# First two projections loaded in quarters and multiplied between the modulation parts, unread products on TensorE, and a last scatter by sample

### What does this kernel compute?

```python
sh1, sc1, g1, sh2, sc2, g2 = jnp.split(cond @ w_mod + b_mod, 6, axis=-1)
h = _rmsnorm(x, norm1_g) * (1 + sc1) + sh1
... = _split_in(h @ w_in + b_in)        # cu, cg, qa, ka, va, qm, km, vm, om, gates
...
x = x + g1 * mix
h = _rmsnorm(x, norm2_g) * (1 + sc2) + sh2
x = x + g2 * _moe(h)
y = _rmsnorm(x, final_g)
```

### What does the change do?

The chunks of the first two projections are loaded in four quarters each, in an order that puts the quarters among the modulation chunks. The order of TensorE's parts changes with it: product (1, 0) now stands between the sum and the use of modulation part 1, and so on. `keep_busy` issues products of a matrix of ones into a PSUM bank that nobody reads then. The last scatter goes sample by sample over all four groups, in place of two groups at a time for both samples. Several semaphores are put together, which leaves the order of work as it was.

```diff
-FIRST_ISSUED = [0, 4, 1, 5, 2, 3]
+FIRST_ISSUED = [(0, None), (4, 0), (1, None), (5, 0), (4, 1), (5, 1), (2, None), (4, 2), (5, 2), (3, None), (4, 3), (5, 3)]
...
-            for c in FIRST_ISSUED:
-                sp.dma_start(ring[:, slot_of(c), :], trunk_w[c]).then_inc(chunk_in[slot_of(c)], 16)
+            for c, part in FIRST_ISSUED:
+                at, n = (0, CHUNK) if part is None else (part * QUARTER, QUARTER)
+                if (c, part) == (C_PROJ[0], 0):
+                    landed = S["first_in"]
+                else:
+                    landed = chunk_in[slot_of(c)] if part in (None, MOD_CHUNKS - 1) else S[f"quarter_in{part}"]
+                sp.dma_start(ring[:, slot_of(c), at:at + n], trunk_w[c, :, at:at + n]).then_inc(landed, 16)
...
             def part_product(i, part, turn=None):
 
-                arrived(pe, C_PROJ[i])
+                if part == MOD_CHUNKS - 1:
+                    arrived(pe, C_PROJ[i])
+                elif i + part == 0:
+                    pe.wait_ge(S["first_in"], 16)
+                else:
+                    pe.wait_ge(S[f"quarter_in{part}"], 32 if part else 16)
...
+            def keep_busy(n):
+
+                for _ in range(n):
+                    pe.matmul(bank[7][:, 0:P], ones[:, :], ones[:, :], start=True, stop=True)
+
             pe.wait_ge(S["ones_made"], 1)
+            keep_busy(14)
             for k in range(KD):
...
             ins.then_inc(S["ssq_split"], 1)
+            keep_busy(4)
             pe.wait_ge(S["ssq_parted"], 1)
             pe.matmul(bank[4][:, TOK:2 * TOK], ones[:, :], ssq_parts, start=True, stop=True).then_inc(S["ssq"], 1)
+            keep_busy(4)
...
             part_turn(0)
+            keep_busy(14)
             part_product(0, 0)
             part_sum(1)
-            part_turn(1)
+            part_product(1, 0, turn=1)
             part_product(0, 1)
-            part_product(1, 0)
             part_sum(2)
             part_product(1, 1, turn=2)
+            part_product(0, 2)
             part_sum(3)
-            part_product(0, 2, turn=3)
-            part_product(1, 2)
+            part_product(1, 2, turn=3)
             for i in range(2):
                 part_product(i, 3).then_inc(S["chunk_used"], 1)
...
-            for pair in range(2):
-                for s in range(2):
-                    if s == 0:
-                        pe.wait_ge(S["y_first"], n_pass)
-                    else:
-                        pe.wait_ge(S["y_kept"], n_pass + 1)
-                    for last in scatter(s, (2 * pair, 2 * pair + 1)):
-                        last.then_inc(S["scattered"], 1)
+            pe.wait_ge(S["y_first"], n_pass)
+            scatter(0)
+            pe.wait_ge(S["y_kept"], n_pass + 1)
+            for last in scatter(1):
+                last.then_inc(S["scattered"], 1)
```

More of the change, by code:

```diff
@@ L39 @@
 CHUNK = 4096
+QUARTER = CHUNK // 4
 RING = 6
@@ L242, in S_ @@
                 S[n] = sem(n)
-        S_("chunk_used x_in par_in gate_in ctx_in last_in2 last_in3 bgu_in router_in bdn_in")
+        S_("quarter_in0 quarter_in1 quarter_in2 first_in chunk_used x_in par_in gate_in ctx_in last_in2 last_in3 bgu_in router_in bdn_in")
         S_("ones_made consts_made pads_made squared ssq ssq_split ssq_parted var root cond_sig cond_ready mod_kept mod_turned "
@@ L247, in hybrid_layer @@
         S_("block_made proj_kept gates_summed gates_kept cg_sig glu_done f_abs f_exp f_log rows_ready w_ready "
-           "km_scaled cols_turned cols_kept em_ready conv_step conv_sum conv_sq conv_sqsum conv_var conv_root "
+           "km_scaled cols_turned cols_kept em_ready conv_step conv_sum conv_sq conv_sqsum "
            "conv_lin conv_sig yc_ready va_turned va_kept v_turned v_kept")
@@ L251, in hybrid_layer @@
         S_("spread decayed keyed ptm_ready summed inter_made inter_kept kw_ready state_made state_kept ns_made "
-           "hm_var hm_root hm_ready hm_turned om_sig ym_ready")
+           "hm_ready hm_turned om_sig ym_ready")
         S_("gate_made merge_made gate_sig merge_read out_made mixed wrs_ready shift_summed brs_ready raw_logits "
@@ L600, in _ @@
             func(sm["em"], sm["cols"][:, 4:8, :], ACT.Exp, scale=-1.0).then_inc(S["em_ready"], 1)
-            act.wait_ge(S["conv_var"], 1)
-            func(rstd[:, :], rstd[:, :], ACT.Sqrt).then_inc(S["conv_root"], 1)
+            act.wait_ge(S["var"], 2)
+            func(rstd[:, :], rstd[:, :], ACT.Sqrt).then_inc(S["root"], 1)
             merge_gate(2)
@@ L638, in _ @@
             merge_gate(9)
-            act.wait_ge(S["hm_var"], 1)
-            func(sm["hvar"], sm["hvar"], ACT.Sqrt).then_inc(S["hm_root"], 1)
+            act.wait_ge(S["var"], 3)
+            func(sm["hvar"], sm["hvar"], ACT.Sqrt).then_inc(S["root"], 1)
             act.dma_start(wrt, w_router).then_inc(S["router_in"], 16)
@@ L662, in _ @@
                 ins.then_inc(S["x2g_made"], 1)
-            act.wait_ge(S["var"], 2)
+            act.wait_ge(S["var"], 4)
             func(rt["rs"], rt["rs"], ACT.Sqrt).then_inc(S["root"], 1)
@@ L710, in _ @@
                 if pair:
-                    act.wait_ge(S["scattered"], 2 * GROUPS)
                     act.wait_ge(S["gained"], 1)
@@ L715, in _ @@
                          accum_out=ss_pairs[:, pair, s:s + 1]).then_inc(S["ssq_tok"], 1)
-            act.wait_ge(S["var"], 3)
+            act.wait_ge(S["var"], 5)
             func(ss, ss, ACT.Sqrt, scale=1.0 / D, bias=eps).then_inc(S["root"], 1)
@@ L905, in _ @@
             dve.wait_ge(S["conv_sqsum"], 1)
-            rstd_from(bank[4][:, TOK:2 * TOK], 4 * P, LN_EPS, "conv_var", "conv_root", 1)
+            rstd_from(bank[4][:, TOK:2 * TOK], 4 * P, LN_EPS, "var", "root", 2)
             link(dve.tensor_tensor(acc, acc, rstd[:, :].unsqueeze(1).to_broadcast([P, 4, TOK]), ALU.mult))
@@ L982, in _ @@
             link(dve.tensor_reduce(sm["hvar"], sq, AX, ALU.add))
-            dve.tensor_scalar(sm["hvar"], sm["hvar"], 1.0 / P, LN_EPS, ALU.mult, ALU.add).then_inc(S["hm_var"], 1)
-            dve.wait_ge(S["hm_root"], 1)
+            dve.tensor_scalar(sm["hvar"], sm["hvar"], 1.0 / P, LN_EPS, ALU.mult, ALU.add).then_inc(S["var"], 1)
+            dve.wait_ge(S["root"], 3)
             link(dve.reciprocal(sm["hvar"], sm["hvar"]))
@@ L1053, in _ @@
                               ).then_inc(S["var"], 1)
-            dve.wait_ge(S["root"], 2)
+            dve.wait_ge(S["root"], 4)
             dve.reciprocal(rt["rs"], rt["rs"]).then_inc(S["rs_made"], 1)
@@ L1179, in _ @@
             dve.wait_ge(S["final_in"], 16)
-            dve.wait_ge(S["scattered"], 2 * GROUPS)
+            dve.wait_ge(S["scattered"], GROUPS)
             def pairs(v):
@@ L1191, in _ @@
             dve.tensor_tensor(ss, ss_pairs[:, 0, :], ss_pairs[:, 1, :], ALU.add).then_inc(S["var"], 1)
-            dve.wait_ge(S["root"], 3)
+            dve.wait_ge(S["root"], 5)
             dve.reciprocal(ss, ss).then_inc(S["rstd_made"], 1)
@@ L1518, in _ @@
             pe.wait_ge(S["pads_made"], 2)
-            pe.wait_ge(S["conv_var"], 1)
+            pe.wait_ge(S["var"], 2)
             pe.wait_ge(S["cols_kept"], 1)
@@ L1677, in turn2, with scatter @@
                 ins.then_inc(S[name], 1)
-            def scatter(s, groups=range(GROUPS)):
+            def scatter(s):
                 out = []
-                for q in groups:
+                for q in range(GROUPS):
                     rows_q = slice(q * SLOTS, (q + 1) * SLOTS)
```

### What does the profiler show before the change?

The page is one execution under the profiler, slowest core; times in us unless marked ns, Lnnn a source line. Parts: engine busy times, 40 slices in busy tenths (PEclk is TensorE's granted clock), DMA queues, the critical chain, the costliest instruction groups (busy, mean ns, idle before and its releaser), DMA issues.

```text
span 1296.5 us, 25658 instructions
## 1 busy us (share of the span) xinstructions
PE 1111.7 (86%) x10254; PEld 568.4 (44%) x10255; DVE 359.9 (28%) x1067; ACT 234.7 (18%) x500; POOL 6.2 (0%) x24
## 2 busy tenths in 40 slices
PE   6999999999999979977996878776796688979795
PEld 4777887888853423322332323222232232323232
DVE  2189224422332212221221222211121122222122
ACT  2231236311141111110110111100010011111012
POOL 1000000000000000000000000000000000000000
PEclk8999999999999989999998999988898898999897
DMA  9999431433769999999999999999999999999996
GB/s 400 422 375 383 145 130 65 147 134 137 308 251 382 430 427 428 428 428 428 429 428 429 429 429 428 428 429 428 429 429 429 429 428 429 429 429 429 429 427 277
DMA packets 35780, 476.30 MB, mean 367 GB/s; under 512 B 3933, under 2 KB 5341, under 8 KB 6911
## 3 DMA queue, kind: packets, MB, share of 16 engines
q1 hardware_dynamic: 34192, 474.18, 87.3%
q10 hardware_dynamic: 1550, 1.58, 0.4%
HBM read 473.65 MB, written 2.10 MB: 367 GB/s over the span
## 4 chain that ended last, share of the span: by engine, by line
PE 53%; DMA 42%; DVE 2%; ACT 1%; issue 1%; SPq 0%; DVEq 0%
DMA big<-in_w_down 31%; PE low L1218 14%; PE bank L1743 14%; DMA big<-in_w_gu 9%; PE bank L1780 7%; PE low L1447 3%; PE bank L1218 2%; PE low L1233 2%; DMA big<-in_trunk_w 1%; PE bank L1705 1%; PE bank L1669 1%; ACT h L469 1%; PE bank L1250 1%; PE bank L1750 1%; PE bank L1675 1%
## 5 line engine op out<-in xcount | busy, mean ns | idle before, releaser
L1743 PE MATMUL bank<-big,h 128*32 128x512 f32 x2816 | 368.3, 649 | 105.1 <-DMA big<-in_w_gu 91.3
L1743 PEld LDWEIGHTS bank<-big,h 128*32 128x32 f32 x2816 | 83.6, 114 | 312.1 <-issue 159.1
L1780 PE MATMUL bank<-big,h 128*32 128x256 f32 x2816 | 179.4, 397 | 38.9 <-DMA big<-in_w_down 30.2
L1218 PE MATMUL low<-h,big 128*128 128x256 f32 x832 | 184.6, 381 | 0.0
L1218 PEld LDWEIGHTS low<-h,big 128*128 128x128 f32 x832 | 156.5, 190 | 24.7 <-issue 3.2
L469 ACT ACTIVATE h<-h 128x256 f32<-128x256 f32 x44 | 18.3, 417 | 719.6 <-DVE h L1165 719.6
L1780 PEld LDWEIGHTS bank<-big,h 128*32 128x32 f32 x2816 | 87.0, 113 | 135.7 <-DMA big<-in_w_down 42.2
L469 ACT ACT_TABLE_LOAD x68 | 87.2, 1283 | 5.0 <-PE bank L1483 1.7
L1176 DVE TENSOR_TENSOR side<-bank,side 128x256 f32<-128x256 f32 x44 | 18.7, 425 | 234.4 <-PE bank L1780 234.4
L1083 DVE TENSOR_SCALAR side<-iota,work 128x32 f32 (+1 forms) x90 | 17.4, 239 | 191.0 <-issue 190.9
L1104 DVE TENSOR_TENSOR h<-bank,h 128x256 f32<-128x256 f32 x45 | 19.1, 425 | 148.1 <-PE bank L1669 148.1
(11 more groups left out here) (275 smaller groups left out, 744.9 us busy)
## 6 DMA issues: line engine op xcount, KB each, us to landing
big<-in_w_gu SPq DMA_DIRECT2D x128, 2048.0 KB, 26.5
big<-in_w_down SPq DMA_DIRECT2D x63, 2048.0 KB, 27.2
big<-in_trunk_w SPq DMA_DIRECT2D x32, 2048.0 KB, 11.9
x<-in_x_t SPq DMA_DIRECT2D x1, 1024.0 KB, 4.8
big<-in_w_down SPq DMA_DIRECT2D x1, 1024.0 KB, 29.7
big<-in_w_down SPq DMA_DIRECT2D x2, 512.0 KB, 31.8
out_y_tok<-x SPq DMA_DIRECT2D x3, 256.0 KB, 2.5
big<-in_c_init_t SPq DMA_DIRECT2D x1, 516.0 KB, 30.4
```

The source lines that it names most:

```text
L1218: ins = pe.matmul(to, w[:, k, b * P:(b + 1) * P], src[:, k, :], start=k == 0, stop=k == KD - 1, skip_group_check=half is not None)
L1743: ins = pe.matmul(up_sum(q), mo["xg"][:, k % 2, k // 2, :], up_weights(expert_slot(e, j), i, q), start=False, stop=k == KD - 1, skip_group ...
L1780: ins = pe.matmul(bank[7][q * SLOTS:(q + 1) * SLOTS, 0:QW], mo["actt"][:, k % 2, k // 2, :], down_weights(expert_slot(e, GU_CHUNKS + j), i ...
```

### What were the times without the change?

| what | value |
|---|---|
| median of three runs | 1298.89 us (1297.87 to 1299.11) |
| profiled execution, its own time | 1298.23 us |
| its span in the trace | 1296.5 us |
| TensorE (PE) busy, share of the span | 86% |
| VectorE (DVE) and ScalarE (ACT) busy | 28% and 18% |
| mean DMA rate over the span | 367 GB/s |
| chain of waits, by engine | PE 53%, DMA 42%, DVE 2%, ACT 1% |
| PE busy, 60 to 350 us | all but 0.6 us |
| DMA share, 140 to 350 us, by stretch | 0.09 to 0.58 |
| DMA rate from 420 us on | about 428 GB/s |

### What was expected?

TensorE was taken to set the end until about 56 us, gains there moving the whole rest forward. 2.7 + 1.9 + 1.8 - 1.8 + 0.7 = 5.3 us at most, taken as 4.7: 1294.2 us, range 1292.2 to 1296.7.

### Faster or slower?

The kernel needs nearly the same time, 0.37% less.

| kernel | median | runs |
|---|---|---|
| before | 1298.89 us | 5, 1297.63 to 1300.07 |
| after | 1293.55 us | 5, 1291.3 to 1295.13 |

The ratio is 0.9963 with a 95% interval of 0.9951 to 0.9975, so the change saves 3.2 to 6.4 us. The profiled execution of after has a span of 1291.8 us, against 1296.5 us.

A forecast was written before the change was run, and what follows sets the result against it.

The forecast's parts named there:

- The idle time between the first product and the next ones: At the start, TensorE's waits for a modulation chunk and the applied turn: about 2.7 us of idle time removed.
- The 0.6 us of waiting for the second modulation chunk: After the first product: the chunk lands at about 18 us, before it is needed, so the 0.6 us wait goes.
- The clock of the first product: First product at the start: 336 ns a pass against 220 ns at full clock, 1.9 us lost and expected back.
- 1.8 us paid for the unread products ahead of it: Ahead of the first real product: 14 unread products take some 3.1 us where 1.3 us was idle.
- The first modulation sum: At the start on TensorE: a faster sum may give 0.7 us.
- 14 unread products take 6 us each time: Part of the slower case: unread products run at half clock; about 1302 us with slower loads, chance of slower 0.04.
- The clock of the second product: The two products after the first: 277 ns a pass against 220 ns at full clock, 1.8 us lost and expected back.
- The last scatter: At the end, leading into ScalarE's squares, 1.25 us on the chain: changes by 0.3 us at most.
- the quarters slow the loads: Part of the slower case: the quarters' smaller rows slow the loads; about 1302 us with half-clock products, chance of slower 0.04.

### Why was the prediction right, and where a step of it missed?

The forecast was 1294.2 us in a range of 1292.2 to 1296.7, and 1293.55 us was measured. The main cause is the new order of the parts with the loads in quarters, which takes away the 2.0 us for which TensorE stood behind the second modulation sum. With the order and the quarters but no unread product the kernel took 1294.57 and 1295.12 us in two sets of runs, ratio 0.9983 each time; quarters in the old order without unread products gave 0.9999, unread products alone 1.0001, the new scatter alone 1.0003. The gain at the start is read below from when TensorE begins the next modulation sum, the first work behind the two projections: at 56.41 us in the profiled execution of the old kernel and at 51.60 us in that of the new one.

- **The idle time between the first product and the next ones: 2.7 us predicted, and right.** In the profile before, TensorE ended the first product at 21.37 us and resumed at 25.98 us, with a sum of 1.96 us between. After, the sum follows the product and the products follow the sum without a gap. The 2.0 us behind the sum go by the order, as product (1, 0) fills the time that the turn of that part takes: from the second modulation sum to the next one behind the projections TensorE took 30.75 us in all six profiled executions with the new order, and 32.74 us in three of four with the old order, one of them with quarters (34.43 us in the fourth). The quarters feed that product: its weights landed at 20.3 us as a quarter and at 26.7 us as a whole chunk in the old kernel, later than the 25.98 us at which that kernel resumed. So the order alone should gain nothing; this is argued from the landings, as the new order with whole loads was not run. The 0.6 us of waiting for the second modulation chunk depends on the execution: whole loads let it land at 20.7, 21.9 and 22.1 us in three of them, quarters at 17.7 to 19.4 us, where about 18 us was predicted.
- **The clock of the first product: 1.9 us to be gained, 1.8 us paid for the unread products ahead of it.** Measured, the product went from 5.38 to 3.62 us and started 1.3 us later. Without those 14 unread products it started 1.75 us earlier than that and took 5.40 us, and the next modulation sum came at 51.63 us against 51.60 us. The time that the full clock gives back there is spent on products that nobody reads.
- **The first modulation sum: 0.7 us predicted, 0.3 us measured.** It takes 1.95 us in place of 2.81, but the opening group of unread products lasts until 7.15 us, and the norm sums behind it start 0.7 us later than before. The forecast had feared that 14 unread products take 6 us each time, at half clock: the opening group did take 6.05 us, the last group of the same size 3.29 us.
- **The clock of the second product: 1.8 us counted as a cost of the old kernel. This is the step that failed.** It was read off one execution, at 8.85 us for 32 passes. Three other kernels with the old order of the parts took 7.16 us for the same passes, with and without unread products, and the next modulation sum then started at 54.73 to 54.95 us in place of 56.41. So of four profiled executions with that order only one had these 1.7 us to be got back. Without them the gain at the start is about 3.2 us (54.73 less 51.52), not 4.8: 2.0 us behind the second modulation sum, and 1.2 us by which that sum starts earlier (20.77 in place of 21.99 us).
- **The last scatter: at most 0.3 us predicted, and right.** The two profiled executions differ there by 0.9 us, but the order of the scatter is not the reason. The old order took 1.38 us at a granted clock of 1.00 and 2.33 us at 0.50; the new one 1.17 us at 1.00 and 2.09 us in an execution where the clock fell to 0.50 in it. Up to the squares that follow, the new order took 0.1 us longer at either clock (1.26 against 1.17 us, 2.21 against 2.12 us). Put into the old kernel alone, the new scatter gave a ratio of 1.0003.

That the sum came out near is in part luck: the term for the second product's clock, which was too large, met a high set of runs of before. These five runs have a median of 1298.89 us, while three larger sets gave 1296.77 to 1296.99 us. In the set with 20 runs of before beside 8 of after the medians lie 3.45 us apart, ratio 0.9975 [0.9963, 0.9987], and with the old scatter put back into the new kernel they lie 3.49 us apart, which agrees with the 3.2 us that the traces show at the start.

How much of it the unread products bring stays open. The kernel without them took 1.6 us longer than with all of them (1295.12 against 1293.52 us) and, in another set, 2.1 us longer than with 22 of the 36 (1294.57 against 1292.49 us); in both pairs the intervals of the ratios overlap. The start explains only part of this: the next modulation sum began at 51.43 and at 53.51 us in two executions without them, and at 51.52 to 52.11 us in three with all of them. The two without them differ mostly by the clock of the first product (3.71 and 5.40 us), and by a wait of 0.57 us for the first modulation chunk. More is lost later, in the first expert pass, more than 350 us behind the last unread product: up to its next stage that pass took 8.0 and 10.1 us without unread products and 5.9 to 7.6 us in four executions with all or most of them, by the granted clock, and 5.9 us in all four executions with the old order, three of them without unread products. No run shows why the clock falls there in some executions, or that the unread products have a part in it.

The forecast had also feared that the quarters slow the loads. This was seen and counted for little: from 10 to 20 us the changed kernel moved 0.5 MB less (367 and 395 GB/s, against 426 and 442), yet from the second modulation chunk on TensorE waited for no load until the two projections were done. In two of the other executions with quarters it waited 0.48 and 0.57 us for the first modulation chunk, which landed at 12.0 and 11.6 us in place of 10.8 to 11.0 us; whether the quarters are the reason is not shown.

### What carries over to other kernels?

When an engine stands between a sum and the use of that sum, look for work that needs neither, and load just the part of its weights that this work reads, ahead of what comes next. The order and the loads belong together: here the quarters gave nothing until the order used them, and the landings say that the order would have had nothing to use without them. A slow stretch in one trace is a cost of that execution: before its time goes into a forecast, see it in a second execution or in a kernel with the same code there. In the same way, before a difference of 1 or 2 us in the totals is put down to a change, follow it through the traces to the place where it arises. Unread products that hold the clock took here about the time that they gave back, so put them only where the engine would stand anyway.

### What did the runs show of the hardware?

TensorE's granted clock is not a property of a line of the kernel. The same passes behind the same wait took 8.85 us in one execution of the old order, with the window from 25 to 30 us at 0.66, and 7.16 us at 1.00 in three kernels alike in that place; the first modulation sum took 2.81, 3.45 and 3.64 us in executions without unread products, and 1.95 us behind them. The same holds later: the first 16 passes of the first expert pass took 1.92 us in six profiled executions, 2.97 us in that of after, in a window at 0.83, and 3.64 us in three, in windows at 0.66 to 0.69. Over the pass this cost nothing to 4.3 us, and it reached the end: between two executions of after it was 1.05 us there and 1.08 us at the start of the last scatter. The Trainium skill, "TensorE: Matmul & The Clock Gate" (Part 1: The HAM clock gate), says that the number of products that run slowly differs from one execution to the next of the same kernel, and that a model should not be fitted to one such count. The traces here agree, with 3.71 and 5.40 us for the same first product in two executions of one kernel. The page puts the penalty of such a ramp at less than 1% of a typical kernel's span; here each such stretch cost 0.9 to 4.3 us of about 1294 us.

With two of the 2 MB loads cut into 512 KB quarters fewer bytes came in: from 10 to 20 us the mean rate was 381 to 389 GB/s in the seven profiled executions with quarters, and 423 to 434 GB/s in the three with whole chunks.
